# A decoder layer on one core: small diagonal blocks of a triangular inverse on VectorE, and other orders at the router and at the last expert

## The diff under test

The 64 diagonal blocks of 16 rows are written to a buffer in HBM, gathered one to a partition, and inverted on VectorE (2, 4, 8, then 16 rows); they are stored and put back on the diagonal of the full matrices, which GpSimd has zeroed. TensorE's levels are then the last three (4, 5 and 6), and the transposes T0 stand after the compression's hidden layer. Half of the first projection of the attention loop is moved ahead of the loop; the last output projection is moved ahead of the router; three calls that only kept TensorE busy become one, and the turned input of the router has a buffer of its own. At the last expert, the down product of the expert before it is split into halves around the last gate and up products.

```diff
+        blk_m = nsa[0:64, 5952:5952 + BLK * (BLK + 1)]
+        blk_x = vnew_[0:64, 0:BLK * (BLK + 1)]
+        blk_w = vnew_[0:64, 384:448]
+        blk_t = vnew_[0:64, 512:1024]
...
-            for name in SLABS[5:]:
+            for name in SLABS[5:-1]:
                 load(name)
+            copied(sp, ("kk", 0)), copied(sp, ("kk", 1))
+            sp.dma_start(rows_out, bst).then_inc(sem("rows_stored"), 16)
+            sp.wait_ge(sem("rows_stored"), 16)
+            for k in range(8):
+                sp.dma_start(blk_m[8 * k:8 * k + 8, 0:BLK * BLK].rearrange("p (r c) -> p r c", c=BLK),
+                             rows_out[BLK * k:BLK * k + BLK, :].rearrange("r (g x) -> g r x", g=8)[:, :, BLK * k:BLK * k + BLK])\
+                    .then_inc(sem("blocks_landed"), 16)
+            sp.wait_ge(sem("blocks_inverted"), 1)
+            sp.dma_start(blocks_out, blk_x[:, 0:BLK * BLK]).then_inc(sem("blocks_stored"), 16)
+            sp.wait_ge(sem("blocks_stored"), 16)
+            sp.wait_ge(sem("inv_zeroed"), 1)
+            for k in range(8):
+                sp.dma_start(rC[BLK * k:BLK * k + BLK, 1024:2048].rearrange("p (g x) -> p g x", g=8)[:, :, BLK * k:BLK * k + BLK],
+                             blocks_out[8 * k:8 * k + 8, :].rearrange("g (r c) -> r g c", c=BLK))\
+                    .then_inc(sem("inv_landed"), 16)
+            load(SLABS[-1])
...
+            qkv(PROJ[0][1], parts=(0,))
...
-                    for tt in range(T2):
-                        pe.wait_ge(sem("U_ready"), tt + 1)
-                        turn4(("T0", tt), lambda hd: invU[tt][:, hd, :])
...
-                copied(pe, ("T0", t) if lv == 1 else ("TP", lv - 1, t))
-                pe.wait_ge(sem("Lm_ready"), 2 * (lv - 1) + t + 1)
-                heads(("P", lv, t), [Lm[lv % 2][:, t]], [invT[t]])
+                copied(pe, ("T0", t) if lv == FIRST else ("TP", lv - 1, t))
+                pe.wait_ge(sem("Lm_ready"), 2 * (lv - FIRST) + t + 1)
+                heads(("P", lv, t), [Lm[(lv - FIRST + 1) % 2][:, t]], [invT[t]])
+            pe.wait_ge(sem("inv_landed"), 8 * 16)
             for t in range(T2):
-                level_input(1, t)
+                turn4(("T0", t), lambda hd: invU[t][:, hd, :])
+            for t in range(T2):
+                level_input(FIRST, t)
             turn_weights(len(steps) - 1)
...
-            for lv in range(1, LEVELS):
-                if lv > 1:
+            for lv in range(FIRST, LEVELS):
+                if lv > FIRST:
                     for t in range(T2):
                         level_input(lv, t)
                         turn4(("UT", lv - 1, t), lambda hd: invT[t][:, hd, :])
-                if lv == 2:
+                if lv == 4:
                     cmp_hidden_turned()
-                elif lv == 3:
-                    cmp_output()
-                elif lv == 4:
+                elif lv == 5:
                     cmp_keys_turned()
-                elif lv == 6:
-                    cmp_weights(0)
                 for t in range(T2):
                     copied(pe, ("P", lv, t))
-                    if lv > 1:
+                    if lv > FIRST:
                         copied(pe, ("UT", lv - 1, t))
                     if lv < LEVELS - 1:
                         heads(("TP", lv, t), [invU[t]], [invP[t]])
                     else:
                         heads(("PU", lv, t), [invP[t]], [invU[t]])
-                if lv == 1:
+                if lv == 4:
                     values(len(steps) // 2 - 1)
-                elif lv == 4:
+                    cmp_output()
+                elif lv == 5:
                     cmp_scores(0)
                     cmp_scores(1)
...
-            cmp_values(0)
-            cmp_weights(1)
+            cmp_weights(0)
             copied(pe, ("uv",))
             pe.wait_ge(sem("qg_ready"), 1)
             heads(("s1",), [kd], [vnew[:, 0]])
+            cmp_values(0)
+            cmp_weights(1)
             heads(("o", 0), [qkm4[:, 0]], [vnew[:, 0]])
-            cmp_values(1)
             copied(pe, ("s1",)), copied(pe, ("wT",)), copied(pe, ("nat", 1, 2))
             heads(("v1",), [invU[1], nwT], [v4[:, 1], S1])
+            cmp_values(1)
...
+            project("yg", 1, 1)
             turn_x2(0, 0)
             turn_x2(0, 1)
             turn_x2(1, 0)
+            turn_x2(1, 1)
             router(0, 0)
             router(0, 1)
-            project("yg", 1, 1)
             def banks_out(*bs):
@@ -980,11 +1005,8 @@
                     pe.wait_ge(bank_read[b], max(n for bb, n in bank.values() if bb == b) + 1)
             banks_out(7)
+            router(1, 0)
             choice(0)
-            keep_busy(2)
-            turn_x2(1, 1)
-            router(1, 0)
-            keep_busy(1)
             router(1, 1)
...
+                    if final:
+                        stream(bD, r, turn, j0 + 4, m_aT, opens=True, half=0)
                     for w, o in enumerate((bG, bU)):
                         stream(o, r, turn, j0 + 6 * par + 2 * w, m_hT[par], pieces=final)
+                    if final:
+                        stream(bD, r, turn, j0 + 4, m_aT, opens=True, half=1)
...
-                    stream(bD, r, turn, j0 + 6 * par + 4, m_aT, opens=True, pieces=final, blocks=(n + 1 if final else None))
+                    if final:
+                        stream(bA, r, turn, j0 + 10, m_hT[0], opens=True, pieces=True, blocks=n + 1)
+                    elif not last:
+                        stream(bD, r, turn, j0 + 6 * par + 4, m_aT, opens=True)
...
+            copied(act, ("hid",))
+            act_(hid, hid, ACT.Gelu_apprx_tanh).then_inc(sem("hid_ready"), 1)
+            o = full(act, ("hidT",))
+            packed = [o[:, P * j:P * j + P].rearrange("p (v w) -> p v w", v=2)[:, :, 0:32] for j in range(2)]
+            evac(("hidT",), [hidT[:, j, :].rearrange("p (v g c) -> p v g c", v=2, g=2)[:, :, :, 0:16] for j in range(2)],
+                 [p_.rearrange("p v (g c) -> p v g c", g=2) for p_ in packed])
+            for t in range(T2):
+                evac4(("P", 5, t), invP[t])
+                evac4(("UT", 4, t), invU[t])
+                if t == 0:
                     root(ssk[0:64, :], "ssk_ready", "sqk_ready")
+            o = full(act, ("kcT",))
+            evac(("kcT",), [kcb[64 * p:64 * p + 64, g, p, :] for g in range(2) for p in range(2)],
+                 [o[0:64, 32 * g:32 * g + 16] for g in range(2) for p in range(2)])
+            for t in range(T2):
+                evac4(("P", 6, t), invP[t])
+                evac4(("UT", 5, t), invU[t])
+                act.wait_ge(sem("smc_ready"), t + 1)
+                act_(smc[t], smc[t], ACT.Exp).then_inc(sem("ec_ready"), 1)
             o = full(act, ("wT",))
...
+                if lv == FIRST:
+                    pool.wait_ge(sem("conv_ready"), 6)
+                    link_as(G.memset(rC[:, 1024:2048], 0.0), "inv_zeroed")
...
+            def blocks_of(v, n):
+                return v.rearrange("p (q y) -> p q y", y=n * (BLK + 1))[:, :, 0:n * BLK].rearrange("p q (r c) -> p q r c", c=BLK)
+            def pairs_of_rows():
+                link(V.memset(blk_x, 0.0))
+                link(V.memset(blk_x[:, 0::BLK + 1], 1.0))
+                dve.wait_ge(sem("blocks_landed"), 8 * 16)
+                link(V.tensor_scalar(blk_x[:, 1:256:2 * (BLK + 1)], blk_m[:, 1:256:2 * (BLK + 1)], -1.0, None, ALU.mult))
+                m, x_ = blocks_of(blk_m, 4), blocks_of(blk_x, 4)
+                b = m[:, :, 0:2, 2:4]
+                w = blk_w[:, 0:16].rearrange("p (q r c) -> p q r c", q=4, r=2)
+                u = blk_t[:, 0:8].rearrange("p (q c) -> p q c", q=4)
+                V.tensor_copy(w[:, :, :, 0], b[:, :, :, 0])
+                link(V.tensor_tensor(w[:, :, :, 1], b[:, :, :, 0], bcast(x_[:, :, 2, 3:4], [64, 4, 2]), ALU.mult))
+                link(V.tensor_tensor(w[:, :, :, 1], w[:, :, :, 1], b[:, :, :, 1], ALU.add))
+                V.tensor_scalar(x_[:, :, 1, 2:4], w[:, :, 1, :], -1.0, None, ALU.mult)
+                link(V.tensor_tensor(u, w[:, :, 1, :], bcast(x_[:, :, 0, 1:2], [64, 4, 2]), ALU.mult))
+                link(V.scalar_tensor_tensor(out=x_[:, :, 0, 2:4], in0=u, scalar=-1.0, in1=w[:, :, 0, :],
+                                            op0=ALU.mult, op1=ALU.subtract))
+            def join_blocks(b):
+                for q in range(BLK // (2 * b)):
+                    m, x_ = blocks_of(blk_m, 2 * b)[:, q], blocks_of(blk_x, 2 * b)[:, q]
+                    w = blk_w[:, 0:b * b].rearrange("p (r c) -> p r c", r=b)
+                    tmp = blk_t[:, 0:b ** 3].rearrange("p (r c i) -> p r c i", r=b, c=b)
+                    link(V.tensor_tensor(tmp, bcast(m[:, 0:b, b:2 * b].unsqueeze(2), [64, b, b, b]),
+                                         bcast(x_[:, b:2 * b, b:2 * b].rearrange("p i c -> p c i").unsqueeze(1), [64, b, b, b]),
+                                         ALU.mult))
+                    link(V.tensor_reduce(w, tmp, AX.X, ALU.add))
```

(139 more changed lines are left out.)

69 lines of the change are left out of this document (12 added, 57 removed).

## What the kernel has to compute

```python
def chunk_gated_delta(q, k, v, g, beta):
    ...
    lmat = jnp.where(strict, jnp.einsum('bhncd,bhnsd->bhncs', kb, k) * decay, 0.0)
    eye = jnp.broadcast_to(jnp.eye(C, dtype=q.dtype), lmat.shape)
    tinv = lax.linalg.triangular_solve(eye + lmat, eye, left_side=True, lower=True, unit_diagonal=True)
    u = jnp.einsum('bhncs,bhnse->bhnce', tinv, vb)
    w = jnp.einsum('bhncs,bhnsd->bhncd', tinv, kb * jnp.exp(g)[..., None])
    ...

def reference(x, ...):
    ...
    x = x + jnp.concatenate([o_nsa, o_gdn], axis=-1) @ w_out[l]
    h = rms_norm(x, ffn_norm_g[l])
    y = moe_ffn(h.reshape(B * T, D), router_w[l], ...)
    x = x + y.reshape(B, T, D)
```

## Where the time went without the edit

| what | before |
|---|---|
| median of 3 executions | 1146.68 us (1143.47 to 1146.72) |
| profiled execution | 1144.71 us, span 1142.8 us |
| TensorE busy | 1086.4 us (95%) |
| VectorE busy | 332.8 us (29%) |
| ScalarE busy | 194.9 us (17%) |
| DMA | 429.88 MB, mean 376 GB/s |
| granted TensorE clock | 0.99 |

### Its profile

One profiled execution on the slowest core, in us unless ns is written; L12 is line 12 of the kernel. 1 busy time (PEld: TensorE's weight loads), 2 busy tenths in 40 slices (PEclk: granted clock), 3 DMA queues, 4 the chain that ended last, 5 costly groups with the idle time before them and its releaser, 6 DMA issues.

```text
span 1142.8 us, 12542 instructions
## 1 busy us (share of the span) xinstructions
PE 1086.4 (95%) x5183; PEld 451.3 (39%) x5183; DVE 332.8 (29%) x726; ACT 194.9 (17%) x384; POOL 32.6 (3%) x44
## 2 busy tenths in 40 slices
PE   8999999999999999999699999999998999999896
PEld 5577587533333333333233333333333233333232
DVE  2366545322131312222212131312222213131312
ACT  4246753410000000100000000000101000000000
POOL 0001240000000000000000000000000000000000
PEclk9999999999999999999899999999999999999999
DMA  9724335799999999999999999999999999999994
GB/s 322 253 92 120 103 148 193 296 415 429 430 433 432 429 432 431 429 433 430 431 428 434 430 431 431 432 431 431 431 433 430 430 432 432 430 433 427 435 417 191
DMA packets 35224, 429.88 MB, mean 376 GB/s; under 512 B 6428, under 2 KB 12028, under 8 KB 21212
## 3 DMA queue, kind: packets, MB, share of 16 engines
q1 hardware_dynamic: 35164, 429.02, 89.6%
HBM read 427.96 MB, written 1.05 MB: 375 GB/s over the span
## 4 chain that ended last, share of the span: by engine, by line
PE 83%; DMA 8%; DVE 3%; ACT 3%; issue 2%; SPq 0%; DVEq 0%; ACTq 0%
PE bank L1064 54%; DMA ring<-in_exp_w_up_dram 7%; PE bank L1115 5%; PE bank L623 4%; PE bank L636 3%; PE bank L653 3%; ACT nsa L1159 3%; PE bank L1001 3%; PE bank L906 2%; PE bank L1033 2%; DVE nsa L1942 2%; PE bank L644 1%; PE bank L1103 1%; DVE nsa L1936 1%; DMA ring<-in_w_in_dram 1%
## 5 line engine op out<-in xcount | busy, mean ns | idle before, releaser
L1064 PE MATMUL bank<-ring,nsa 128*64 128x512 f32 x2464 | 544.8, 597 | 12.8 <-ACT nsa L1159 6.5
L1064 PEld LDWEIGHTS bank<-ring,nsa 128*64 128x64 f32 x2464 | 174.6, 137 | 364.1 <-issue 347.3
L1159 ACT ACTIVATE nsa<-bank 128x512 f32<-128x512 f32 (+7 forms) x153 | 77.5, 526 | 502.8 <-PE bank L1033 234.9
L1064 PE MATMUL bank<-nsa 128*64 128x512 f32 x608 | 134.3, 594 | 1.9 <-ACT nsa L1159 1.4
L1924 DVE TENSOR_SCALAR nsa<-bank 128x512 f32<-128x512 f32 x32 | 22.1, 692 | 234.9 <-PE bank L1064 234.9
L1950 DVE COPY nsa<-bank 64x512 f32<-64x512 f32 x32 | 22.2, 694 | 214.0 <-PE bank L1064 214.0
L1156 ACT ACTIVATE nsa<-nsa 128x512 f32<-128x512 f32 (+3 forms) x36 | 21.3, 594 | 347.4 <-DVE nsa L1924 347.4
L1064 PEld LDWEIGHTS bank<-nsa 128*64 128x64 f32 x608 | 43.0, 137 | 87.8 <-issue 84.5
L1115 PE MATMUL bank<-nsa 128*128 128x512 f32 x128 | 59.5, 604 | 12.5 <-ACT nsa L1159 12.5
L1936 DVE TENSOR_SCALAR nsa<-bank 128x512 f32<-128x512 f32 (+1 forms) x33 | 22.3, 675 | 160.7 <-PE bank L1064 160.7
L1033 PE MATMUL bank<-rA,nsa 128*64 128x512 f32 x256 | 60.4, 592 | 0.1
(11 more groups left out here) (222 smaller groups left out, 613.8 us busy)
## 6 DMA issues: line engine op xcount, KB each, us to landing
ring<-in_exp_w_gate_dram SPq DMA_DIRECT2D x22, 4096.0 KB, 31.7
ring<-in_exp_w_up_dram SPq DMA_DIRECT2D x22, 4096.0 KB, 32.0
ring<-in_exp_w_down_dram SPq DMA_DIRECT2D x21, 4096.0 KB, 31.0
nsa<-in_exp_w_down_dram SPq DMA_DIRECT2D x6, 4096.0 KB, 28.0
nsa<-in_exp_w_up_dram SPq DMA_DIRECT2D x5, 4096.0 KB, 31.3
nsa<-in_exp_w_gate_dram SPq DMA_DIRECT2D x5, 4096.0 KB, 36.1
ring<-in_exp_w_down_dram SPq DMA_DIRECT2D x9, 2048.0 KB, 12.8
ring<-in_exp_w_gate_dram SPq DMA_DIRECT2D x8, 2048.0 KB, 12.4
```

The lines of the kernel that those rows point to most:

```text
L1064: i = pe.matmul(o[64 * fh:64 * fh + 64, :], lt, wc, start=(opens and cc == 0), stop=(cc == 7), skip_group_check=True)
L1159: return nc.scalar.activation(o, i, ACT.Copy)
```

## A guess before measuring

The weight stream was taken to bound the kernel from the first experts on, with a TensorE chain ahead holding it back. Terms 7 + 2 + 2 = 11 us off 1146.7 gave 1136 us, range 1129 to 1145.

## Measured

The edit saved 0.59% of the run time.

| | before | after |
|---|---|---|
| median (5 executions each) | 1144.83 us (1143.47 to 1146.72) | 1138.84 us (1136.50 to 1139.95) |
| profiled execution, span | 1144.71 us, 1142.8 us | 1136.93 us, 1135.0 us |
| TensorE busy | 1086.4 us | 1072.2 us |
| DMA | 429.88 MB | 430.58 MB |

The ratio is 0.9941, 95% interval 0.9930 to 0.9952: the kernel is faster, by 6.0 us if the medians are compared and by some 6.8 us if the ratio is taken.

A forecast was written before the change was run, and what follows sets the result against it.

The forecast's parts named there:

- the three levels of the inverse: Front, TensorE: levels 1 to 3 go; after losses on blocks and waits, about 7 us net are gained.
- the router's order: Before the experts: last output projection ahead of turns and first router half frees its slot 2.2 us sooner; 2 us gained.
- the last expert: End: half of the preceding down product fills TensorE's idle 3 us between last up and down products; about 2 us gained.
- The prediction's premise: Experts to end: bound by the weight stream; a shorter front moves the stream and the end by about as much.
- the 14 us: Front, levels 1 to 3: of 17.6 us on TensorE about 3.8 stay, so about 14 us go.
- the blocks' arrival: Front, inverse: blocks land at 139 to 143 us, as TensorE comes at about 140; 1 to 3 us lost.
- the chains: Front: Gelu chain, compressed keys and softmax ahead of the last subtraction show as waits of some 5 us.

## Review

### Why the prediction was right on the direction, and where its sum failed

The prediction was 1136 us, faster by 11 us: 7 for the three levels of the inverse that leave TensorE, 2 for the router's order, 2 for the last expert. Measured were 6.0 us (1144.83 to 1138.84, ratio 0.9941, interval 0.9930 to 0.9952). That 1136 came within 3 us of the time is in part luck: the sum counted 4 us for two steps that gave nothing and some 2 too many for the inverse, it left out a step that gave 1.6 to 2.6 us, and it started from a time before that was 1.9 us too long (1146.7).

**The main cause is the inverse.** With the blocks of 16 on VectorE alone, and everything else as before, the kernel took 1140.41 us, 4.75 less than before (ratio 0.9958, 0.9942 to 0.9974); in the traces the way from the first attention projection to the first expert's gate product shrank by 5.3 us, falls of TensorE's granted clock left out. The prediction's premise held: the experts' stage is full of weights (DMA 1.00, 431 GB/s in both), takes 893.8 to 895.3 us from the first gate to the last down product in seven of the eight kernels traced (897.5 in the other), and so the end follows the moment at which TensorE comes to the experts (230.3 us before, 221.6 after).

**Where the other 9 of the 14 us went.** The step said that some 14 us of work leave TensorE, that 1 to 3 us are lost on the blocks' arrival, and that the Gelu chain, the compressed keys and the softmax show as waits of some 5 us. From the product of the compression's hidden layer to the first expert TensorE took 91.8 us before, 0.55 of them waits; in the kernel with the blocks alone it took 88.2, with 7.95 us of waits and 1.6 of a fall of the clock. So 12.7 us of work left, a little less than 14, and 7.4 came back as waits, which leaves the 5.3. In the changed kernel the waits among the three levels were 2.53 for the Gelu, 1.49 for the compressed keys, and 1.15 + 0.33 + 1.25 towards the end of the inverse, 6.8 in all, and 0.76 for the blocks, whose arrival just as TensorE comes to them (139.5 us, forecast 139 to 143) was read rightly. So the mechanism was right and its sizes were off.

What made the waits was shown from two sides. A kernel that leaves out the store, the gather and the VectorE steps and scatters unit blocks early took 1138.87 us, the same time: TensorE's wait for the blocks went, but one of 1.13 us for the hidden layer's sum came in its place, so the round trip is hidden behind steps that take as long. A kernel with the Gelu and one square root as copies, which drops three table loads of 1.28 us, took 1132.42 us: the waits of 2.53, 1.49 and 1.15 fell to 0.99, 0 and 0, and the front by 4.7 us. Before, with six levels, ScalarE made three such loads in the same stage (at 146.4, 157.8 and 170.0 us) and TensorE did not wait for them. The prediction named the chains, but not the table loads in them.

**The router's order, 2 us forecast, 0 measured.** The step was that a slot which comes free 2.2 us sooner moves the stream. With the old order put back the time was 1138.80 us against 1138.84. The load into that slot did go out 2.4 us sooner, measured back from the first expert's gate product (13.4 against 11.0 us ahead of it). But the last of the ten slots was loaded no sooner (5.3 against 5.2 us ahead), and the next one comes free only 3.7 us into the first expert with either order, so the DMA fell to 0.51 between 224 and 228 us. The binding slot was the next one in the ring, not the one that the change freed.

**The last expert, 2 us forecast, 0 measured.** The step was that half of a down product fills the 3 us in which TensorE waits for the activation. With the down product whole again the time was 1138.01 us, if anything shorter. Moving the half, some 3.5 us, out of the way should have let the last up product start that much sooner, but the gate and up products waited for weights that were still arriving (0.40 and 1.26 us), and it started only 1.5 us sooner after the gather than before. Then the half took 3.6 us where before the gap was 2.6 (1122.30 to 1124.87), 1.8 of it waits, and the transposes stood behind it: before, up and down began 9.6 us apart, now 11.5. Over the whole, from the gather's end to the last down product, it is 26.5 us against 26.2.

**What the prediction left out.** It gave the half projection ahead of the attention loop no term. With it put back into the loop the kernel took 1141.39 us, 2.55 more than the changed one (ratio to before 0.9969, 0.9956 to 0.9982). The wait of 2.05 us that it fills comes back as one of 1.70 us a step later; what the traces show as gained is the clock, which fell to half behind the 2.05 us before and made 32 matmuls last 8.86 in place of 7.07 us. The clock does not fall behind every such wait, so this rests on few traces: with the blocks alone the wait of 2.05 us stood there too, the clock did not fall behind it in the one execution traced, and the kernel was only 1.6 us slower than the changed one (1140.41). The profile before had both numbers, in a stretch that the prediction did not read.

The shares, 4.75 and 2.55 us with about 0 twice, come to 7.3 against 6.0 measured; the difference is within their intervals. The two profiled executions differ by 7.8 us, and 1.5 of that lies ahead of the first projection (51.31 against 49.82 us), where the clock of the first 20 us was 0.91 in the one and 1.00 in the other.

### What to carry to other kernels

When work leaves the busiest engine, look at what it was hiding: list the steps of the other engines that ran beside it, table loads among them, and see whether what is left is long enough for them; here, with three loads of 1.28 us dropped, the front was 4.7 us shorter, nearly as much as the removed levels gave. A buffer that comes free sooner is worth something only if it is the one that the stream waits for last, so follow the ring one slot further than the change. And read the start of the chain too: behind a wait of 2 us there the clock fell in two traces of three, and the matmuls that came next took 1.8 us longer.

### What the runs showed of the hardware

The granted clock fell behind short waits, but not each time. Behind a wait of 2.05 us it fell in two traces of three, behind the wait for the Gelu (2.41 to 2.53 us) in three of six, behind one of 1.70 us in one of five. Each fall shows over two or three of the profile's windows of 2 us, with 0.50 to 0.51 in the lowest, and cost 1.5 to 1.8 us, beside waits of 1.7 to 2.4 us. In the kernel that scattered unit blocks it fell behind the wait for the Gelu; its window at 148 us:

```profile
148.00:150.00 2.00, 2.00 (x11) 2.00 (x11) 0.42 (x1) 0.20 (x2) 0.00 (x0) 0.50 1.07 459
```

In the changed kernel it did not, behind nearly the same wait; its window at 148 us:

```profile
148.00:150.00 2.00, 2.00 (x13) 0.96 (x13) 1.12 (x2) 0.00 (x0) 0.00 (x0) 1.00 1.13 483
```

The Trainium skill (TensorE: Matmul & The Clock Gate, Part 1) gives two states of this clock, 1.2 and 2.4 GHz; the windows of 0.50 and 1.00 agree, and the values between them fit windows that hold both. The clock at the start goes with when the work begins: the first attention projection came at 49.8 to 50.5 us where the first 20 us read 1.00 (three traces), at 51.3 to 52.0 where they read 0.91 (four), and at 53.5 where they read 0.83 (one).

Of the way through HBM, the store of 512 KB took 9.2 us from issue to landing, while the DMA was 0.81 busy (108 to 118 us) with other loads as well, and the eight scatters of 8 KB took 5.0 us to issue and 1.8 us each to land. Of all this TensorE's wait of 0.76 us ahead of the transposes shows.
